# Attention outputs in full fp32 on column halves of TensorE, in a hybrid decoder layer

**Profiler page.** How to read it: one execution, slowest core, us unless ns; L and a number is a source line. 1 busy time by engine, 2 the same in 40 slices (tenths; PEclk the granted TensorE clock), 3 DMA queues, 4 the chain that set the end, 5 groups by cost and what they waited for, 6 DMA issues and landing times.

```text
span 597.6 us, 9317 instructions; the slowest of 8 cores (595.0 to 597.6 us)
## 1 busy us (share of the span) xinstructions
PE 579.9 (97%) x3640; PEld 508.9 (85%) x3640; DVE 499.0 (83%) x780; ACT 344.2 (58%) x445; POOL 36.1 (6%) x62
## 2 busy tenths in 40 slices
PE   8699999999999999999999999999999999999995
PEld 5699898998998998989989898888658987888884
DVE  4667789896996896887878999899957869999994
ACT  5658363543433543335435446968657578877873
POOL 2323100010010010100100010000000000000000
PEclk9899999999999999999999999999999999999999
DMA  8903743933722823515626669999999969999940
GB/s 242 323 12 106 222 143 104 254 102 101 220 70 73 242 76 104 144 42 172 179 65 180 182 219 295 296 315 337 334 305 311 343 207 311 336 342 313 342 143 36
DMA packets 34575, 121.65 MB, mean 204 GB/s; under 512 B 4753, under 2 KB 4913, under 8 KB 34514
## 3 DMA queue, kind: packets, MB, share of 16 engines
q1 hardware_dynamic: 32256, 116.93, 62.4%
q0 software_dynamic: 2128, 3.96, 2.4%
q10 hardware_dynamic: 146, 0.16, 0.1%
HBM read 120.36 MB, written 0.66 MB: 202 GB/s over the span
## 4 chain that ended last, share of the span: by engine, by line
PE 88%; DVE 5%; DMA 3%; ACT 2%; issue 1%; SPq 1%; DVEq 0%; ACTq 0%
PE ps L455 26%; PE ps L712 19%; PE ps L422 16%; PE ps L439 8%; PE ps L514 5%; PE ps L436 4%; PE ps L838 4%; DMA xin<-x 3%; PE ps L819 2%; DVE w_lo L400 2%; PE ps L973 2%; PE ps L731 1%; PE ps L821 1%; PE ps L872 1%; DVE xn L510 1%
## 5 line engine op out<-in xcount | busy, mean ns | idle before, releaser
L400 DVE TENSOR_TENSOR w_lo<-w_raw,w_hi 128x1024 fp32r<-128x1024 f32 x114 | 137.3, 1231 | 13.3 <-ACT w_hi L393 13.0
L393 ACT ACTIVATE w_hi<-w_raw 128x1024 fp32r<-128x1024 f32 x118 | 120.8, 1052 | 23.6 <-PE ps L439 16.4
L712 PE MATMUL ps<-w_hi,h_b 128*128 128x256 f32 x384 | 69.8, 282 | 0.0
L439 PE MATMUL ps<-h_b,w_hi 128*128 128x260 f32 (+1 forms) x256 | 62.2, 320 | 0.0
L712 PEld LDWEIGHTS ps<-w_hi,h_b 128*128 128x128 f32 x384 | 59.5, 189 | 0.0
L455 PE MATMUL ps<-w_hi,n_t 128*128 128x512 f32 x176 | 57.7, 399 | 0.0
L712 PE MATMUL ps<-w_lo,h_b 128*128 128x256 f32 x192 | 53.9, 281 | 0.0
L712 PE MATMUL ps<-w_hi,h_a 128*128 128x256 f32 x256 | 46.4, 282 | 0.4 <-DVE u_acc L1451 0.4
L422 PE MATMUL ps<-h_a,w_hi 128*128 128x512 f32 (+1 forms) x144 | 43.2, 386 | 1.3 <-DVE h_a L524 1.3
L436 PE MATMUL ps<-h_b,w_lo 128*128 128x130 f32 (+1 forms) x256 | 43.8, 252 | 0.0
L436 PEld LDWEIGHTS ps<-h_b,w_lo 128*128 128x128 f32 x256 | 41.5, 189 | 0.3
(11 more groups left out here) (257 smaller groups left out, 1282.3 us busy)
## 6 DMA issues: line engine op xcount, KB each, us to landing
w_raw<-wt SPq DMA_DIRECT2D x121, 512.0 KB, 6.3
raw_mid<-wt SPq DMA_DIRECT2D x36, 512.0 KB, 10.3
raw_more<-wt SPq DMA_DIRECT2D x28, 512.0 KB, 12.2
raw_early<-wt SPq DMA_DIRECT2D x13, 512.0 KB, 8.0
xin<-x SPq DMA_DIRECT2D x8, 512.0 KB, 13.3
raw_late<-wt SPq DMA_DIRECT2D x7, 512.0 KB, 9.5
raw_last<-wt SPq DMA_DIRECT2D x6, 512.0 KB, 9.6
row<-rows POOLq DMA_DIRECT2D x3, 512.0 KB, 10.1
```

The costliest lines, as they stand in the source:

```text
L393: act.activation(hi, source, ACT.Copy).then_inc(w_hi_done, 1)
L400: eng.tensor_tensor(lo, source, hi.bitcast(F32), ALU.subtract).then_inc(w_lo_p if by_pool(n) else w_lo_v, 1)
L439: last = pe.matmul(both, w[HI][:, block], moving(kd), start=(kd == 0), stop=(kd == KD - 1))
L712: last = pe.matmul(o, x(kd)[a], both_tiles(n, b, kd), start=(kd == 0 and a == b), stop=(kd == KD - 1 and a == LO))
```

**Starting point.**

- median of 3 runs: 599.94 us (598.68 to 600.48)
- profiled execution, its time: 599.43 us
- span of its slowest core: 597.6 us (cores 595.0 to 597.6)
- TensorE busy: 579.9 us, 97% of the span, 3640 matmuls
- VectorE busy: 499.0 us, 83%
- ScalarE busy: 344.2 us, 58%
- granted TensorE clock: 0.992 to 0.995

**Computes.**

```python
s = jnp.einsum("bqhd,bkhd->bhqk", q[:, q0:k_end], k[:, :k_end]).astype(jnp.float32) * scale
decay = c[:, :, q0:k_end, None] - c[:, :, None, :k_end]
s = jnp.where(causal, s + decay, -jnp.inf)
p = jax.nn.softmax(s, axis=-1)
outs.append(jnp.einsum("bhqk,bkhd->bqhd", p.astype(v.dtype), v[:, :k_end]))
```

**Modification.** The transposed probabilities and the values are each copied once, unrounded, in fp32 (`pt`, `vals`); no parts of either are made. `outputs(e)` multiplies, for each of the 8 token blocks and each head, the head's own 64 value columns with its own 128 probability columns; head 0's result goes to partitions 0 to 63 and head 1's to partitions 64 to 127 of the same bank. The result of a pair is now one 128x128 block, read once by each of ScalarE and VectorE. Waits and the order of the value tiles follow from this; two placeholders keep the memory layout.

```diff
-    odd_first = (kind == VALUE) != (n % SPLIT == SPLIT - 1)
-    for e in (2 * g + 1, 2 * g) if odd_first else (2 * g, 2 * g + 1):
+    for e in (2 * g + 1, 2 * g) if n % SPLIT == SPLIT - 1 else (2 * g, 2 * g + 1):
...
-        vh = sb("vh", [P, 2, TB, P], R32)
-        pt = sb("pt", [P, 2, TB, 2 * P], R32)
+        vals = sb("vals", [P, 3, TB, P])
+        sb("room", [P, T])
+        pt = sb("pt", [P, TB, 2 * P])
...
+        def pair_values(e):
+
+            return vals[:, 1 + e // 2 % 2 if e % 2 else 0, :, :]
...
             def outputs(e):
-                pe.wait_ge(pt_lo, 2 * e + 2)
-                pe.wait_ge(v_lo, values_done(e))
+                pe.wait_ge(pt_ready, 2 * e + 2)
+                pe.wait_ge(v_saved, values_done(e))
...
                 for j in range(TB):
-                    for a, b in PASSES:
-                        last = pe.matmul(out_bank(e)[:, 0:2 * P], vh[:, a, j, :], pt[:, b, j, :],
-                                         start=(j == 0 and a == b), stop=(j == TB - 1 and a == LO))
+                    for h in range(2):
+                        last = pe.matmul(out_bank(e)[head(h), 0:P], pair_values(e)[:, j, head(h)], pt[:, j, head_cols(h)],
+                                         start=(j == 0), stop=(j == TB - 1))
                 last.then_inc(pv_done, 1)
...
             def values_out(s):
 
                 splits.before(T_V[s])
                 act.wait_ge(gemm_done, T_V[s] + 2)
-                if s % 2:
-                    odd_saved(s // 2, 1)
-                    even_hi(s // 2, 1)
-                else:
-                    act.wait_ge(v_lo, 3 * (s // 2))
-                    act.activation(v_raw[:, :, :, :], psum[1][:, :].rearrange("p (j q c) -> p q j c", q=2, c=P),
-                                   ACT.Copy).then_inc(v_saved, 1)
+                g, half = s // 2, s % 2
+                if g:
+                    act.wait_ge(pv_done, 2 * g - 1)
+                act.activation(vals[:, 0:2 + g % 2:1 + g % 2, 4 * half:4 * half + 4, :],
+                               psum[1][:, :].rearrange("p (j q c) -> p q j c", q=2, c=P), ACT.Copy).then_inc(v_saved, 1)
...
-                    rounded(act, pt[:, HI, :, head_cols(h)], by_block(psum[2 + h]), pt_hi)
+                    act.activation(pt[:, :, head_cols(h)], by_block(psum[2 + h]), ACT.Copy).then_inc(pt_ready, 1)
...
-                for h in range(2):
-                    rounded(act, o_t[head(h), e, HI, :], out_bank(e)[head(h), head_cols(h)], o_hi)
+                rounded(act, o_t[:, e, HI, :], out_bank(e)[:, 0:P], o_hi)
...
-                for h in range(2):
-                    v.wait_ge(pt_hi, 2 * e + h + 1)
-                    remainder(v, pt[:, LO, :, head_cols(h)], by_block(psum[2 + h]), pt[:, HI, :, head_cols(h)], pt_lo)
...
-                for h in range(2):
-                    v.wait_ge(o_hi, 2 * e + h + 1)
-                    remainder(v, o_t[head(h), e, LO, :], out_bank(e)[head(h), head_cols(h)], o_t[head(h), e, HI, :], o_lo)
-                if e + 2 == PAIRS:
-                    odd_saved_lo(e // 2)
+                v.wait_ge(o_hi, e + 1)
+                remainder(v, o_t[:, e, LO, :], out_bank(e)[:, 0:P], o_t[:, e, HI, :], o_lo)
```

More of the change, by code:

```diff
@@ L272, in build @@
         with ExitStack() as s0:
-            v_raw = sb("v_raw", [P, 2, TB // 2, P], scope=s0)
+            sb("kk_room", [P, TB // 2, 2 * P], scope=s0)
             kk = sb("kk", [P, 2, T], R32, scope=s0)
@@ L297, in build @@
         prob = sb("prob", [P, 2, T])
-        c_st = pt[0:NH, 0, :, :].rearrange("p j t -> p (j t)").rearrange("p (s t) -> p s t", s=2)
+        c_st = pt[0:NH, :, :].rearrange("p j t -> p (j t)").rearrange("p (s t) -> p s t", s=2).bitcast(R32)
         c_rows = nc.dram_tensor("c_rows", (NH, 2, T), F32, kind="Internal").ap()
@@ L320, in build @@
         rows_set, rows_in = sems("rows_set", "rows_in")
[L321 to L324, removed]
+        q_rows, qb_trans, q_hi, q_lo, k_hi, k_lo, v_saved = sems(
+            "q_rows", "qb_trans", "q_hi", "q_lo", "k_hi", "k_lo", "v_saved")
+        s_ready, m_ready, e_ready, r_ready, p_ready, t_done, pt_ready, pv_done, o_hi, o_lo = sems(
+            "s_ready", "m_ready", "e_ready", "r_ready", "p_ready", "t_done", "pt_ready", "pv_done", "o_hi", "o_lo")
         first_half_read = sem("first_half_read")
@@ L557, in row_part @@
             return psum[1][:, (i + 1) % 3 * GROUP_W:((i + 1) % 3 + 1) * GROUP_W]
-        def value_part(q):
-            return psum[1][:, :].rearrange("p (j q c) -> p q j c", q=2, c=P)[:, q, :, :]
+        def pair_values(e):
+            return vals[:, 1 + e // 2 % 2 if e % 2 else 0, :, :]
         def values_done(e):
-            return 3 * (e // 2) + 2 + e % 2
+            return e // 2 * 2 + 2
         def head_cols(h):
@@ L653, in _ @@
                     .then_inc(bias_in, 16)
-            pool.wait_ge(v_lo, values_done(PAIRS - 1))
             load_row(R_GATE_C)
@@ L754, in keys @@
                 if e >= 2:
-                    pe.wait_ge(o_lo, 2 * (e - 1))
+                    pe.wait_ge(o_lo, e - 1)
                     pe.wait_ge(y_ready, sum(len(bs) for bs in FACTORS[:e]))
@@ L762, in values @@
                     pe.wait_ge(f_dve, 1)
-                if s == 1:
-                    pe.wait_ge(v_lo, 1)
                 if s - 2 in ROW_GROUPS:
@@ L767, in values @@
                     pe.wait_ge(b_rows, 2 + (s - 2) // 2)
-                if s % 2:
+                if s:
                     pe.wait_ge(v_saved, s)
-                elif s:
-                    pe.wait_ge(v_lo, values_done(s - 2))
                 if s == PAIRS - 1:
-                    pe.wait_ge(o_lo, 2 * (PAIRS - 2))
+                    pe.wait_ge(o_lo, PAIRS - 2)
                     pe.wait_ge(q_lo, PAIRS)
@@ L879, in ready_ga @@
                     pe.wait_ge(conv_done, KD)
-                    pe.wait_ge(pt_lo, 2 * PAIRS)
+                    pe.wait_ge(pt_ready, 2 * PAIRS)
                     column_sums(psum[3][:, 0:P], u_acc, mean_ps)
@@ L893, in _ @@
                 else:
-                    pe.wait_ge(o_lo, 2 * e)
+                    pe.wait_ge(o_lo, e)
                     own_gemm(pe, T_GC, KD, psum[1], own)
@@ L932, in ready_b @@
                     column_sums(psum[3][:, HALF:HALF + P], u_sq, var_ps)
-                pe.wait_ge(o_lo, 2 * k + 2)
+                pe.wait_ge(o_lo, k + 1)
             own_gemm(pe, T_OB, KD, psum[1], lambda k: block(o_t, k), ready_b)
@@ L1125, in _ @@
             rounded(act, mask_r[:, :], mask_f[:, :], const_r)
[L1127 to L1147, removed]
             def values_out(s):
@@ L1201, in _ @@
             load_table(ACT.Exp)
-            act.wait_ge(gemm_done, T_V[0] + 2)
-            odd_saved(0, 0)
-            even_hi(0, 0)
+            values_out(0)
             rows_out(T_Q[0], row_room(u_acc, 0), psum[3][:, 0:GROUP_W], q_rows)
@@ L1211, in _ @@
                     queries_hi(e + 1)
-                else:
-                    odd_saved_hi(e // 2)
                 for h in range(2):
@@ L1223, in _ @@
                     splits.before(FIRST[e])
[L1224 to L1227, removed]
                 if e + 2 == PAIRS:
@@ L1434, in _ @@
                     block_lo(b - 1)
[L1435 to L1446, removed]
             r = slice(0, NH)
@@ L1559, in _ @@
             splits.before(T_V[0])
-            even_lo(0, 0)
             splits.before(T_Q[0])
@@ L1582, in _ @@
                     queries_lo(e + 1)
-                    if e % 2:
-                        odd_saved_lo(e // 2)
-                    elif e:
-                        even_saved_lo(e // 2)
                     conv_a(BRANCHES[e - 1][-1] if e else 0)
@@ L1595, in _ @@
                         splits.before(T_V[e + 1])
-                        even_lo(e // 2, 1)
                 else:
```

**Predicted.** TensorE was taken to bound the kernel where the change acts; output products were to save 8 x (1.1 - 0.3) = 6.4 us, rounded down to 5.5, giving 594.5 us, range 590.5 to 606.

**Effect.** The edit saved 1.4% of the run time.

The changed kernel takes 591.15 us, against 600.21 us for the kernel before on the same chip: both medians over four executions. One execution of each kernel was disturbed (644.65 and 614.88 us) and is left out of the ratio, which is 0.9857, 95% interval 0.984 to 0.9875: 8.6 us less. The granted clock is 0.993 to 0.996 on the cores, as before.

The account below looks back on a forecast made before the run.

Parts of the forecast that it names:

- TensorE sets the time in the attention, so the price of the output products decides: Between 100 and 150 us TensorE is busy for all 50.00 us, so the TensorE price of the output products decides.
- Work taken from VectorE and ScalarE gives almost nothing back: Sixteen probability remainders, 19.5 us in all, and the value parts are off the path: at most some tenths of a microsecond.
- A full fp32 matmul is two records of about 111 ns for 128 columns, and column halves run at the same time as row halves do: Output products: 32 records a pair, 1.78 us if column halves run together, 1.1 less than before.
- The other way that was named: Output products: the halves take turns, 8 x 0.7 us plus changes of layout, about 606 us; chance of slower 0.32.
- The support from the score products: Six 512-column score matmuls on two row halves take 148 ns each, where one alone would want over 210.
- the deduction of 0.3 us a pair for a change of array layout and imperfect overlap: Output products: 0.3 us a pair taken off the 1.1 us gain, leaving 8 x (1.1 - 0.3) = 6.4 us.
- the 0.9 us rounded off for the weight loads: Output products: the gain of 6.4 us rounded down to 5.5 for what the weight loads of the halves may cost.

**Why the prediction was right.**

It gave 594.5 us in a range of 590.5 to 606, and the time was 591.15 us: the direction and the mechanism held, and the deductions were sized too cautiously. The time lies 0.65 us inside the lower end of the range. The main cause of the 8.6 us is that the two column halves of the array compute at the same time, which brings the output products of a pair of heads from 2.87 to 1.90 us: with the same matmuls in an order in which the halves do not alternate, the kernel took 601.55 us.

- **TensorE sets the time in the attention, so the price of the output products decides: right.** Between 100 and 150 us TensorE is busy for 50.00 of 50.00 us before and after. The stretch from the first scores to the end of the attention shrank by 7.4 us, against the 8 x (2.87 - 1.90) = 7.8 us that the products themselves lost. One place was overlooked: at the scores of the second pair TensorE now arrives early enough to wait 0.24 us for VectorE, which it did not before. That is most of the 0.4 us between the two figures, and there a faster TensorE would wait longer.
- **Work taken from VectorE and ScalarE gives almost nothing back: right.** VectorE's busy time fell by 30.0 us. With the 16 probability remainders put back, and TensorE held until they are made as before, VectorE was busy 18.8 us longer and the kernel took 590.83 us, no more than without them. The slack is in the trace of that kernel: in the first pair the last remainder ends at 94.8 us and the output products start at 112.6; in the last pair, where it is closest, at 378.1 and 386.6. The value parts were never put back alone, but a kernel without any parts and with the whole array for the output products took 4.6 us longer in the attention, all of it the price of those products.
- **A full fp32 matmul is two records of about 111 ns for 128 columns, and column halves run at the same time as row halves do: right, and the main cause of the measured gain.** In the changed kernel the records start in couples, 6 to 7 ns apart and 109 ns from couple to couple. With the same matmuls in another order, all of head 0 before head 1, the starts are 109 ns apart one by one, a pair took 3.26 us in place of 1.90, and the kernel went from 0.9857 to 1.0045 of the time before: alternating the halves is worth 11.3 us. The load width was the same in both, 137 ns a load. The Trainium skill, "TensorE: Matmul & The Clock Gate", section "Why this matters for your kernels", says that small matmuls with outputs in different partition groups land in different column groups and overlap, and gives 2.38 times for three tiles; the 3.26 / 1.90 = 1.72 times for two halves here agree with the rule, and in a dense stretch, two records in 109 ns in place of one, it is 2.
- **The other way that was named, that the halves take turns because each narrow weight load keeps its full length or the second record holds up the other head: it did not happen.** In the alternating order neither is seen. Its price was put at 606 us; the order in which the halves hardly overlap took 601.55 us, so the loss was of the forecast sign and somewhat smaller.
- **The support from the score products: sound, with one figure that no row has.** Six matmuls of 512 columns on row halves in 0.89 us, 148 ns each, were set against 107 to 120 ns per 256 columns for one alone. The traces give 120 ns for the output products before and 118 for the value products, but not 107. That 118 is 8.52 us for 72 of them. By it one alone would want 236 ns, and the argument is the stronger.
- **What was mis-sized: the deduction of 0.3 us a pair for a change of array layout and imperfect overlap, and the 0.9 us rounded off for the weight loads.** The gain per pair came out as 0.97 us (2.87 to 1.90) where 1.1 less 0.3 was written; 1.90 is 0.12 us above the ideal 1.78, not 0.3. At the entry to the products the first record starts 0.21 us after the last value product (112.95 to 113.16 us) where 0.11 us was usual before (113.55 to 113.66), which is about 0.1 us, and the second couple of records comes 0.05 us late. The overlap itself is complete. The loads cost nothing to be seen: a couple takes the 109 ns that one record takes alone. 6.4 us, cut to 5.5, was the forecast for the stage; 7.4 were measured in the profiles.
- **The rest, from 7.4 to 8.6 us, is not traced to the change.** In the profiles 0.6 us lie ahead of the first scores and 0.4 behind the attention, in unchanged work; the interval of the ratio is itself 1 us wide to either side.

In one line: going over to full fp32 costs 8 x (3.45 - 2.87) = 4.6 us if the array is used whole (603.02 us was measured for that kernel, with a ratio that makes it 4.4 us slower than the one before), and the column halves give 8 x (3.45 - 1.90) = 12.4 us back. "True FP32: 4 passes through PE array", says the Trainium skill, "FP8 and Floating Point Precision", section "TensorE Precision Notes"; the trace agrees roughly, since a block of 256 columns costs two records of 216 ns against 120 ns for one pass in fp32r, 3.6 times as much. Three passes over both heads computed four blocks of which two were thrown away; halves drop those, and that pays for the fourth pass.

**What to carry to other kernels.**

Where a product computes blocks that are thrown away because two small problems share the array, give each its own half and alternate them record by record: here the order alone was worth 11.3 us. Then count passes against wasted blocks: full fp32 was dearer than three fp32r passes on the whole array, and cheaper on halves. Relief of an engine whose results lie ready 8 us or more before they are used was worth nothing here: 18.8 us of VectorE's busy time more or less did not show.

**What the runs showed of the hardware.**

- A full fp32 matmul shows as two records, and the second does not keep the other half from starting. With the halves alternating, two records start every 109 ns, 6 to 7 ns apart; on one half alone one record starts every 109 ns; the mean duration is 276 ns in both. A record's own duration says nothing of its cost.
- The two column halves write the same bank of the partial sums, on different partitions, at full speed: a couple takes the same 109 ns as one record alone.
- The records need not start in the order of the program, as far as the trace tells: with all of head 0 ahead of head 1, twelve records start 109 ns apart (160 after the first), then eight start within 0.39 us, then they are 109 ns apart again. In either order just two records of a pair last 323 ns and the others 272 or 273; with the heads alternating these are the first two, one on each half, and with the heads in turn the first and the fourteenth, although head 0 has sixteen. The records do not name their half, so this is inferred.
- Weight loads hide behind matmuls even on the same array rows: in the changed kernel TensorE's matmuls are busy for 50.00 of 50.00 us and the loads for 46.87. The Trainium skill, "TensorE: Matmul & The Clock Gate", section "The mechanism", says that a load overlaps a running matmul only when its row group differs, and also that a load into the background weight buffer is pulled ahead. The traces do not bear out the first as it stands: in the value products whole-array loads, of 189 ns each, and products of 256 columns on the same rows follow each other every 118 ns. The measurement decides.
- Open: whether three fp32r passes on column halves would be quicker still than full fp32 there. No run here has a time for it.
